# LayerNorm in a hybrid encoder layer: input loaded in two halves that reach the row's end, statistics as one contiguous broadcast from GpSimd's queue, multiply and subtract per block

## Chip, cores and metric

One Trainium2 chip, the same program on 8 cores, each on its own part of the sequence. The metric is device time in microseconds of the slowest core.

## The reference, cut to what matters

Four layers. Each layer takes an RMSNorm, one wide projection (w_in), three head groups beside each other (a convolution group, sliding-window attention, memory attention), each multiplied by a SiLU gate, and one output projection (w_out) that is added to the residual. The change lies in the convolution group:

```python
u = a_val * jax.nn.sigmoid(a_glu)
conv_in = jnp.concatenate([conv_left, u], axis=1)
c = causal_dwconv(conv_in, conv_w, conv_b)             # width 31, 512 channels
c = jax.nn.silu(layer_norm(c, conv_ln_g, conv_ln_b))   # per frame, over the 512 channels
c = c @ w_pw + b_pw
y_a = c * jax.nn.silu(a_gate)
```

with layer_norm as (x - mean) * rsqrt(mean of squares of (x - mean) + eps) * g + b.

## The kernel before, in words

Every engine walks the same list of events, the plan, and does its own part of each. `make_plan` writes it: it runs the big matmuls in a fixed order with a modelled duration, and hangs everything else on it with `at(time, kind, ...)`; the sorted list is the order of instructions on every engine and DMA queue. The time in the plan only orders; the waits on semaphores do the rest. So an instruction that waits holds all that is behind it on its engine.

Big matmuls: "p" (L981) is a tile of the input projection, "o" (L1148, L1153) one of the output projection. A unit is one 128-column block of weights, in three tiles. Weights are loaded from GpSimd's queue (L719) into a ring of six buffers, each load waiting for the last use of the unit six back. Tiles "p" of the gates go through Tanh on ScalarE (L1225) and a product on VectorE (L1439, L1447), which frees the PSUM bank. Beside them run the window attention (S, T, AV: L1041 to L1069, with transposes by DMA from SP, L819) and the memory attention (MS, MT, MA).

The convolution writes its result from `cst` to the DRAM tensor `cd` in a phase-split layout (4096 rows: 512 channels times 8 phases h; columns t, frame = 8t + h), 16 groups of channels, event "Sa". Matmuls with ones collect sum and sum of squares (Sp); LS (L1594 and following), La (ScalarE, Ln and Exp) and Lb (L1606) turn these into `lst`: per frame the mean times rstd, and rstd. The statistics go to DRAM (`ld`) so that they can be read back repeated over 128 partitions.

The LayerNorm itself runs in four quarters k of time. A quarter has w columns t in each of 8 phases (w = 44, 40, 36, 32 in layers 0 to 3), and the last quarter has 2 more. Its events:

- Lb on SP (L877, L878): five stores of the statistics to `ld`.
- LR on SP (L897 to L904): four loads of the input, one for each block c of 128 channels (L897), and two broadcast loads of the statistics (L901). For k = 3 the 2 columns at the end come as transfers of their own: four of input (L899), two of statistics (L904). For k > 0 the loads wait until the quarter before has been used, as there is one buffer.
- L1 on VectorE (L1613, L1615): one multiply by rstd and one subtract over all four blocks. L1613 waits until all loads of the quarter have landed.
- LT: for each block c Tanh (L1305) and Identity (L1307) on ScalarE, then VectorE's (tanh + 1) * v into `cbb` (L1622). One `cbb` buffer: quarter k waits for the projections of k - 1.
- PW: four tiles of the pointwise projection on TensorE (L1132), each drained on VectorE by a product with the gate (L1633). TensorE waits for all four blocks of the quarter.

After the LayerNorm come "ol" (SP, L919: loads of the residual, the first five ahead of the output tiles), and "o". The first output tile waits for the last PW.

In the plan, with tl the time of LS, LR of quarter k stands at tl + 7 + pitch * k, L1 8 later and LT 11.5 later, pitch being at most 24.

Of the kernel before, what the change touches and what calls it, by code (L numbers as in the profile page):

```python
# [13 lines left out]
L = 4  # L14
# [276 lines left out]
def make_plan():  # L291
# [40 lines left out]
    for l in range(L):  # L332
# [141 lines left out]
def build_body(nc, es):  # L474
# [21 lines left out]
    ld = [nc.dram_tensor("ld%d" % l, [16 * (conv_len(l) - 8)], F32).ap() for l in range(L)]  # L496
# [94 lines left out]

    def ln_width(l, k):
        return (conv_len(l) - 10) // 4 + (2 if k == 3 else 0)

    def lnx_of(l, k):
        w = ln_width(l, k)
        return at(za, 11072, 32 * w, F32).rearrange("p (c h t) -> p c h t", c=4, h=8)

    def cbb_of(l, k):
        w = ln_width(l, k)  # L600
        return at(za, 16960, 32 * w, BF16).rearrange("p (c t) -> p c t", c=4)

    def rows_of_ln(l, k):
        w = ln_width(l, k)
        return at(za, 19904, 16 * w, F32).rearrange("p (k h t) -> p k h t", k=2, h=8)
# [16 lines left out]
    ls_ln = sem("ls_ln"); ls_rs = sem("ls_rs"); ls_mr = sem("ls_mr"); ld_st = sem("ld_st"); ln_land = sem("ln_land")  # L622
# [77 lines left out]
    with nc.Block() as block:  # L700

        @block.gpsimd
        def _(e):
# [4 lines left out]
            for ev in plan:  # L708
# [19 lines left out]
                elif kind == "small":  # L728
                    l = ev[1]
                    if l > 0:  # L730
                        e.wait_ge(toe_set, 16 * l)
                        full(e, ("AV", l - 1, "s"))
                        e.wait_ge(ln_sub, 4 * l)
# [11 lines left out]
                elif kind == "mn":  # L745
                    _, l, b = ev
                    e.wait_ge(par_land, 16 * (l + 1))
                    e.wait_ge(m_land, 16 * (2 * (l - 1) + b + 1))
                    for q in range(0, KC, 4):
                        x = stage[0][:, q:q + 4, :]  # L750
                        mm = e.tensor_tensor(out=x, in0=x, in1=par[l % 2][:, 16 + q:20 + q].unsqueeze(2).to_broadcast([128, 4, 128]), op=ALU.mult)
                    mm.then_inc(m_xg, 1)
                elif kind == "p" and ev[2] < 4 and ev[3] == 2:
                    _, l, c, i = ev
                    freed(e, ev)
                    e.tensor_scalar(out=u32[:, c, :], in0=u32[:, c, :], scalar1=0.5, scalar2=None, op0=ALU.mult).then_inc(u32_half, 1)
                elif kind == "wp":
                    l = ev[1]
                    full(e, ("MA", l, mem_tiles(l)[-1]))
                    full(e, ("MA", l, mem_tiles(l)[-2]))  # L760
                    e.dma_start(out=wpw, in_=w_pw_d[l].rearrange("p (m f) -> p m f", m=4)).then_inc(wpw_land, 16)
                elif kind == "Sa":
                    _, l, gp = ev
                    n = conv_len(l) - 4
                    src = cst[r_no[("CV", l, gp)] % 2][:, 0:2 * n].rearrange("p (g t) -> p g t", g=2)
                    if gp == 0:
                        full(e, ("mkv", l, 7))
                    else:
                        e.wait_ge(sq_read, 15 * l + gp)
                    freed(e, ("CV", l, gp))  # L770
                    e.tensor_copy(out=sqc_of(l)[:, 0], in_=src).then_inc(sa_cast, 1)
                elif kind == "hs" and ev[1] == 3:
                    _, l, i, g = ev
                    t0, n = out_tiles(3)[i]
                    y = xf[:, 4 * g + 2:4 * g + 4, t0 - 512:t0 - 512 + n]
                    e.wait_ge(rs_set, 3 * l + i + 1)
                    e.tensor_tensor(out=y, in0=y, in1=acc[:, t0 - 512:t0 - 512 + n].unsqueeze(1).to_broadcast([128, 2, n]), op=ALU.mult).then_inc(y_pool, 1)

        @block.sync
        def _(e):  # L780
            e.dma_start(out=par[0][:], in_=par_d[0]).then_inc(par_land, 16)
            e.dma_start(out=fpar[:], in_=fpar_d).then_inc(fpar_land, 16)
            for ev in plan:
# [87 lines left out]
                elif kind == "Lb":  # L871
                    l = ev[1]
                    n = conv_len(l) - 4
                    e.wait_ge(ls_mr, l + 1)
                    w = ln_width(l, 0)
                    for k in range(4):
                        e.dma_start(out=ld[l][16 * w * k:16 * w * k + 16 * w].rearrange("(k h t) -> h k t", k=2, h=8), in_=lst[:, :, w * k:w * k + w]).then_inc(ld_st, 16)  # L877
                    e.dma_start(out=ld[l][64 * w:64 * w + 32].rearrange("(k h t) -> h k t", k=2, h=8), in_=lst[:, :, n - 2:n]).then_inc(ld_st, 16)  # L878
                elif kind == "LR":
                    _, l, k = ev  # L880
                    n = conv_len(l) - 4
                    if k == 0:
                        full(e, ("LS", l))
                        e.wait_ge(u_st[0], 32 * (l + 1))
                        e.wait_ge(u_st[1], 32 * (l + 1))
# [3 lines left out]
                        full(e, ("MA", l, "s"))  # L889
                        e.wait_ge(ld_st, 80 * (l + 1))  # L890
                    else:
                        e.wait_ge(cbb_set, 16 * l + 4 * k)
                    w = ln_width(l, 0)
                    src = cd[l].rearrange("(c p h) t -> p c h t", c=4, h=8)
                    stat = ld[l][16 * w * k:16 * w * k + 16 * w].rearrange("(k h t) -> k h t", k=2, h=8)
                    for c in range(4):
                        e.dma_start(out=lnx_of(l, k)[:, c, :, 0:w], in_=src[:, c, :, w * k:w * k + w]).then_inc(ln_land, 16)  # L897
                        if k == 3:
                            e.dma_start(out=lnx_of(l, k)[:, c, :, w:w + 2], in_=src[:, c, :, n - 2:n]).then_inc(ln_land, 16)  # L899
                    for r in range(2):  # L900
                        e.dma_start(out=rows_of_ln(l, k)[:, r, :, 0:w], in_=stat[r].unsqueeze(0).to_broadcast([128, 8, w])).then_inc(ln_land, 16)  # L901
                        if k == 3:
                            tail = ld[l][64 * w + 16 * r:64 * w + 16 * r + 16].rearrange("(h t) -> h t", h=8)
                            e.dma_start(out=rows_of_ln(l, k)[:, r, :, w:w + 2], in_=tail.unsqueeze(0).to_broadcast([128, 8, 2])).then_inc(ln_land, 16)  # L904
                elif kind == "ol":
# [258 lines left out]
        def _(e):  # L1164
            for ev in plan:
# [131 lines left out]
                elif kind == "LT":  # L1297
# [5 lines left out]
                    e.wait_ge(ln_sub, 4 * l + k + 1)  # L1303
                    x = lnx_of(l, k)[:, c].rearrange("p h t -> p (h t)")
                    e.activation(out=t[:, 0:n2], in_=x, func=AF.Tanh, bias=d[:, 4 + c:5 + c], scale=d[:, c:c + 1]).then_inc(th_set, 1)  # L1305
# [36 lines left out]
        def _(e):  # L1342
            e.memset(onesD[:], 1.0 / 2048)
            e.memset(onesD32[:], 1.0 / 2048).then_inc(zero_set, 1)
            for ev in plan:
# [243 lines left out]
                elif kind == "LS":  # L1589
                    l = ev[1]  # L1590
                    n = conv_len(l) - 4
                    if l > 0:
                        e.wait_ge(ld_st, 80 * l)
# [13 lines left out]
                elif kind == "L1":  # L1607
                    _, l, k = ev
                    w = ln_width(l, k)
                    e.wait_ge(ln_land, 480 * l + (96 * (k + 1) if k < 3 else 480))  # L1610
                    x = lnx_of(l, k).rearrange("p c h t -> p c (h t)")
                    r = rows_of_ln(l, k).rearrange("p k h t -> p k (h t)")
                    e.tensor_tensor(out=x, in0=x, in1=r[:, 1, :].unsqueeze(1).to_broadcast([128, 4, 8 * w]), op=ALU.mult).then_inc(ln_mul, 1)  # L1613
                    e.wait_ge(ln_mul, 4 * l + k + 1)
                    e.tensor_tensor(out=x, in0=x, in1=r[:, 0, :].unsqueeze(1).to_broadcast([128, 4, 8 * w]), op=ALU.subtract).then_inc(ln_sub, 1)  # L1615
                elif kind == "LT":
                    _, l, k, c = ev
                    w = ln_width(l, k)
                    if c == 0 and k > 0:
                        full(e, ("PW", l, k - 1, 3))  # L1620
                    e.wait_ge(ln_v, lt_no[ev] + 1)
                    e.scalar_tensor_tensor(out=cbb_of(l, k)[:, c, :].rearrange("p (t h) -> p t h", h=8), in0=th[th_no[ev] % 2][:, 0:8 * w].rearrange("p (h t) -> p t h", h=8),  # L1622
                                           scalar=1.0, in1=lnx_of(l, k)[:, c].rearrange("p h t -> p t h"), op0=ALU.add, op1=ALU.mult).then_inc(cbb_set, 1)
                elif kind == "PW":
                    _, l, k, m = ev
                    n = 8 * ln_width(l, k)
# [4 lines left out]
                    c0 = 128 * l + 8 * ln_width(l, 0) * k  # L1631
                    y = gA[:, m, c0:c0 + n]
                    e.scalar_tensor_tensor(out=y, in0=ps[:, 0:n], scalar=bh, in1=y, op0=ALU.add, op1=ALU.mult).then_inc(ps_done(ev), 1)  # L1633
# [28 lines left out]
```

## Time and profile before

| | us |
|---|---|
| median of three runs | 2842.14 |
| the three runs | 2813.95, 2842.14, 2845.69 |
| profiled execution, its own time | 2823.83 |
| its span on the slowest core (core 5) | 2822.3 |
| spans of the eight cores | 2709.6 to 2822.3 |

| engine | busy us on core 5 | share |
|---|---|---|
| TensorE, matmul | 2325.7 | 82% |
| VectorE | 1290.3 | 46% |
| ScalarE | 1021.7 | 36% |
| GpSimd | 272.9 | 10% |

325.06 MB went in 415376 DMA packets, 301472 of them under 512 bytes. TensorE is the busiest engine over the span as a whole; this is an average over stages, and what a stage waits for is read in the stage. The LayerNorm stages are the stretches 450 to 650, 1200 to 1400, 1875 to 2050 and 2515 to 2670.

### The profile page before, as it was taken

Reading aid. Unit: us, or ns where it says so; the run is one execution under the profiler, and the core shown is the slowest. Engines: PE = TensorE matmul, PEld = TensorE weight load, DVE = VectorE, ACT = ScalarE, POOL = GpSimd, SP = SyncE. Lnnn points to the kernel's source line nnn. Section 1 sums busy time; section 2 is a strip of 40 time slices with the busy share of each in tenths; the row PEclk is TensorE's granted clock in tenths of the full one; section 3 lists DMA queues with packets and bytes.
Section 4 is the critical chain, followed back from the end, with each engine's and each line's share of the span. In section 5 each row is a group of like instructions: output and inputs, shape, how many; then the busy total and the mean of one; then the engine's idle time right before and its main releaser. Section 6 shows DMA issues by size and latency. Waiting matters only on the chain.

```text
span 2822.3 us, 47372 instructions; the slowest of 8 cores (2709.6 to 2822.3 us)
## 1 busy us (share of the span) xinstructions
PE 2325.7 (82%) x15104; PEld 1341.1 (48%) x15104; DVE 1290.3 (46%) x2907; ACT 1021.7 (36%) x2966; POOL 272.9 (10%) x414
## 2 busy tenths in 40 slices
PE   4898987848999988868399999978499878877596
PEld 3454543414545555534155555544255555544364
DVE  5333764523353347645234435755234424755335
ACT  6443444312332444433134244443134233433133
POOL 1000110000002001100000200100000300100003
PEclk9999998979999999989699999999799999989798
DMA  8467565443765676655187677754377587654375
GB/s 232 89 95 106 107 112 83 68 69 69 202 179 102 102 120 110 103 78 77 25 196 191 131 118 125 122 93 75 54 178 196 113 97 122 119 95 69 70 153 162
DMA packets 415376, 325.06 MB, mean 115 GB/s; under 512 B 301472, under 2 KB 364320, under 8 KB 412576
## 3 DMA queue, kind: packets, MB, share of 16 engines
q0 software_dynamic: 40672, 136.38, 31.3%
q1 hardware_dynamic: 374464, 185.65, 29.1%
q8 instruction: 129, 2.11, 0.3%
q14 instruction: 111, 0.91, 0.1%
HBM read 355.67 MB, written 61.81 MB: 148 GB/s over the span
## 4 chain that ended last, share of the span: by engine, by line
PE 54%; DMA 15%; DVE 11%; ACT 8%; issue 7%; SPq 4%; DVEq 0%; POOL 0%; ACTq 0%; POOLq 0%
PE ps L981 27%; PE ps L1148 9%; PE ps L1153 9%; DMA za<-ld 6%; DMA hx<-hx 4%; DMA ud<-za 2%; ACT hx L1247 2%; SPq L897 2%; DVE hx L1550 2%; DVE negm L1529 2%; ACT th L1305 1%; DMA za<-ud 1%; PE ps L1107 1%; PE ps L1132 1%; PE ps L1041 1%
## 5 line engine op out<-in xcount | busy, mean ns | idle before, releaser
L981 PE MATMUL ps<-hx,ring 128*128 128x512 bf16 (+9 forms) x7328 | 1391.4, 348 | 97.2 <-DVE gt L1447 69.0
L981 PEld LDWEIGHTS ps<-hx,ring 128*128 128x128 bf16 x7328 | 718.5, 100 | 678.0 <-issue 158.0
L1247 ACT ACTIVATE hx<-ps,negm 128x192 bf16<-128x192 f32 x608 | 250.1, 417 | 471.1 <-DVE negm L1529 470.9
L1148 PE MATMUL ps<-gy,ring 128*128 128x448 bf16 (+4 forms) x1536 | 306.5, 334 | 0.0
L1153 PE MATMUL ps<-gy,ring 128*128 128x512 bf16 (+6 forms) x1536 | 300.3, 337 | 1.8 <-DVE gt L1447 1.8
L1529 DVE TENSOR_REDUCE negm<-ps 128x2 f32<-128x386 f32 (+1 forms) x308 | 168.9, 551 | 200.0 <-PE ps L1048 199.8
L1641 DVE TENSOR_TENSOR za<-ps,za 128x512 f32<-128x512 f32 (+6 forms) x192 | 112.3, 585 | 306.3 <-PE ps L1153 302.4
L1148 PEld LDWEIGHTS ps<-gy,ring 128*128 128x128 bf16 x1536 | 148.0, 97 | 116.3
L1153 PEld LDWEIGHTS ps<-gy,ring 128*128 128x128 bf16 x1536 | 143.6, 98 | 117.1 <-issue 5.6
L1320 ACT ACTIVATE hx<-za,par 128x448 bf16<-128x448 f32 (+4 forms) x144 | 94.2, 654 | 275.8 <-DVE za L1641 275.8
L1225 ACT ACTIVATE th<-ps 128x512 f32<-128x512 f32 (+6 forms) x192 | 97.7, 510 | 246.3 <-PE ps L981 244.8
L719 POOL DMA_DIRECT2D ring<-w_in_r x151 | 81.2, 539 | 1092.3 <-PE ps L981 877.7
L1132 PE MATMUL ps<-za,zb 128*128 128x352 bf16 (+7 forms) x256 | 54.0, 359 | 157.0 <-DVE za L1622 145.6
L1447 DVE SCALAR_TENSOR_TENSOR gt<-th,ps 128x320 bf16<-128x320 f32 (+6 forms) x144 | 83.5, 580 | 197.8 <-ACT th L1225 197.7
L1041 PE MATMUL ps<-biasP_s,identb 128*128 128x386 bf16 x304 | 101.6, 334 | 57.1 <-ACT hx L1247 54.4
L1550 DVE TENSOR_SCALAR hx<-hx,rec 128x192 bf16<-128x192 bf16 (+1 forms) x616 | 117.9, 265 | 9.5 <-DVE rec L1544 0.7
L1247 ACT ACTIVATION_READ_ACCUMULATOR hx<-ps,negm 128x1 f32 x608 | 120.2, 198 | 0.0
L1209 ACT ACTIVATE gy<-ps 128x448 bf16<-128x448 f32 (+4 forms) x96 | 48.7, 508 | 175.6 <-PE ps L981 175.5
L1132 PEld LDWEIGHTS ps<-za,zb 128*128 128x128 bf16 x256 | 26.8, 112 | 178.9 <-issue 166.1
L1650 DVE TENSOR_TENSOR za<-za 128x320 f32<-128x320 f32 (+6 forms) x180 | 108.2, 601 | 5.0 <-ACT za L1331 4.6
L1276 ACT ACTIVATE zb<-ps,mneg 128x256 bf16<-128x256 f32 (+1 forms) x168 | 78.0, 471 | 83.1 <-DVE mneg L1557 83.0
L1613 DVE TENSOR_TENSOR za<-za 128x1408 f32<-128x1408 f32 (+7 forms) x16 | 23.0, 1437 | 181.1 <-DMA za<-ld 181.1
(180 smaller groups left out, 2513.9 us busy)
## 6 DMA issues: line engine op xcount, KB each, us to landing
ring<-w_in_r POOLq DMA_DIRECT2D x152, 512.0 KB, 7.0
ring<-w_out_r POOLq DMA_DIRECT2D x64, 512.0 KB, 6.5
ring<-w_mkv_r POOLq DMA_DIRECT2D x32, 512.0 KB, 7.4
xscr<-za SPq DMA_DIRECT2D x48, 256.0 KB, 3.0
xscr<-za SPq DMA_DIRECT2D x48, 232.0 KB, 6.6
za<-xb SPq DMA_DIRECT2D x8, 1024.0 KB, 12.9
za<-xscr SPq DMA_DIRECT2D x32, 256.0 KB, 6.3
za<-xscr SPq DMA_DIRECT2D x32, 232.0 KB, 5.0
```

What stands on the lines that cost most here:

```text
L981: mm = e.matmul(ps[:, 0:n], lhsT=wt[:, 128 * k:128 * k + 128], rhs=hT[:, k, t0:t0 + n], start=k == 0, stop=k == KC - 1)
L1041: e.matmul(ps[:, 0:386], lhsT=identb[:], rhs=biasP[:, j, :], start=True, stop=False)
L1132: mm = e.matmul(ps[:, 0:n2], lhsT=wpw[:, m, 128 * c:128 * c + 128], rhs=cbb_of(l, k)[:, c, :], start=c == 0, stop=c == 3)
L1148: e.matmul(ps[:, 0:nm], lhsT=w, rhs=y, start=False, stop=False)
L1153: mm = e.matmul(ps[:, 0:n], lhsT=w, rhs=y, start=k == 0, stop=k == KC - 1)
L1225: e.activation(out=t[:, 0:n], in_=ps[:, 0:n], func=AF.Tanh, scale=0.5).then_inc(th_set, 1)
L1247: x = e.activation(out=P[b][:, o:o + 192], in_=ps[:, 1 + 192 * kv:193 + 192 * kv], func=AF.Exp, bias=negm[b][:, q:q + 1], scale=1.0, accum ...
L1320: e.activation(out=hT[:, m, t0:t0 + n], in_=x[:, 0:n], func=AF.Copy, scale=par[(l + 1) % 2][:, m:m + 1])
L1529: e.tensor_reduce(out=m, in_=sc, axis=AX, op=ALU.max, negate=True).then_inc(s_max, 1)
L1550: x = e.tensor_scalar(out=p, in0=p, scalar1=rec[a % 2][:, q:q + 1], scalar2=None, op0=ALU.mult)
L1641: e.tensor_tensor(out=x[:, 0:n], in0=ps[:, 0:n], in1=x[:, 0:n], op=ALU.add).then_inc(ps_done(ev), 1)
L1650: e.tensor_tensor(out=acc[:, a0:a0 + n], in0=acc[:, a0:a0 + n], in1=sqt[r % 2][:, 0:n], op=ALU.add).then_inc(acc_add, 1)
```

## The change

Two halves hf of time instead of four quarters for the loads, and for multiply and subtract; the quarters stay for LT and PW. With q = (conv_len - 10) / 4, half 0 is 2q columns and half 1 is 2q + 6, to the end of the row; six columns instead of two at the end, so four of them are computed and not used, and PW of k = 3 is drained in two pieces. The statistics are stored by two DMAs and loaded by one contiguous broadcast per half, all from GpSimd's queue. The input loads of half 0 no longer wait for the statistics, and those of half 1 wait, block by block, for LT of k = 1. L1 is done per block c. `cbb` has two buffers, so LT of quarter k waits for PW of k - 2. The first "ol" waits for the last LT instead of the last conv group. The input now lies at the start of `za`.

```diff
-        at(tl + 6.0, "Lb", l)
-        tn = tl + 7.0
-        te = start[("o", l, 0, 0)] - 8.0
-        pitch = min((te - (tn + 22)) / 3, 24.0)
+        at(tl + 4.0, "Lb", l)
+        for c in range(4):
+            at(tl + 0.5 + 0.01 * c, "LR", l, 0, c)
+        at(tl + 4.1, "Lr", l, 0)
+        tn = tl + 13.0
+        f = min((start[("o", l, 0, 0)] - 8.0 - tn) / 86.0, 1.0)
+        t_of = [tn + 4.0, tn + 4.0 + 16.0 * f, tn + 56.0 * f, tn + 72.0 * f]
+        for c in range(4):
+            at(tn + 1.5 * c, "L1", l, 0, c)
+            at(t_of[1] + 5.0 + 0.01 * c, "LR", l, 1, c)
+            at(tn + 51.0 * f + 1.5 * c, "L1", l, 1, c)
+        at(t_of[1] + 5.1, "Lr", l, 1)
         for k in range(4):
-            t = tn + k * pitch
-            at(t, "LR", l, k)
-            at(t + 8.0, "L1", l, k)
             for c in range(4):
-                at(t + 11.5 + 1.2 * c, "LT", l, k, c)
-                at(max(t + 18.0, end[("p", l, 11, 2)] + 1.0) + 1.2 * c, "PW", l, k, c)
+                at(t_of[k] + 1.2 * c, "LT", l, k, c)
+                at(max(t_of[k] + 6.5, end[("p", l, 11, 2)] + 1.0) + 1.2 * c, "PW", l, k, c)
...
     def lnx_of(l, hf):
...
+        return at(za, 0, 32 * half_width(l, 1), F32).rearrange("p (c x) -> p c x", c=4)[:, :, 0:8 * w].rearrange("p c (h t) -> p c h t", h=8)
+    def lnq_of(l, k):
+        o = quarter(l) * (k % 2)
+        return lnx_of(l, k // 2)[:, :, :, o:o + ln_width(l, k)]
+    def rows_of_ln(l, hf):
+        return at(za, 12032, 16 * half_width(l, hf), F32)
...
GpSimd:
+                elif kind == "Lb":
+                    e.wait_ge(ls_mr, l + 1)
+                    w = 2 * quarter(l)
+                    e.dma_start(out=ld[l][0:16 * w].rearrange("(k h t) -> h k t", k=2, h=8), in_=lst[:, :, 0:w]).then_inc(ld_st, 16)
+                    e.dma_start(out=ld[l][16 * w:16 * n].rearrange("(k h t) -> h k t", k=2, h=8), in_=lst[:, :, w:n]).then_inc(ld_st, 16)
+                elif kind == "Lr":
+                    if hf == 0:
+                        full(e, ("LS", l))
+                        e.wait_ge(u_st[0], 32 * (l + 1))
+                        e.wait_ge(u_st[1], 32 * (l + 1))
+                        e.wait_ge(ld_st, 32 * (l + 1))
+                        src = ld[l][0:16 * w]
+                    else:
+                        e.wait_ge(ln_sub, 8 * l + 4)
+                        src = ld[l][16 * w:16 * (conv_len(l) - 4)]
+                    e.dma_start(out=rows_of_ln(l, hf), in_=src.unsqueeze(0).to_broadcast([128, 16 * half_width(l, hf)])).then_inc(lr_land, 16)
SP:
+                    if hf == 0 and c == 0:
+                        full(e, ("LS", l))
+                        e.wait_ge(cst_st[0], ring_uses(0, last))
+                        e.wait_ge(cst_st[1], ring_uses(1, last))
+                    elif hf == 1:
+                        e.wait_ge(cbb_set, 16 * l + 5 + c)
+                    w = 2 * quarter(l)
+                    src = cd[l].rearrange("(c p h) t -> p c h t", c=4, h=8)[:, c, :, w * hf:w * hf + half_width(l, hf)]
+                    e.dma_start(out=lnx_of(l, hf)[:, c], in_=src).then_inc(lx_land[c], 16)
...
                     if n_in == 0:
-                        full(e, ("CV", l, 15))
-                    if n_in == 5:
                         e.wait_ge(cbb_set, 16 * (l + 1))
VectorE:
+                    n8 = 8 * half_width(l, hf)
+                    e.wait_ge(lx_land[c], 16 * (2 * l + hf + 1))
+                    e.wait_ge(lr_land, 16 * (2 * l + hf + 1))
+                    e.tensor_tensor(out=x, in0=x, in1=r[:, n8:2 * n8], op=ALU.mult).then_inc(ln_mul, 1)
+                    e.wait_ge(ln_mul, 8 * l + 4 * hf + c + 1)
+                    e.tensor_tensor(out=x, in0=x, in1=r[:, 0:n8], op=ALU.subtract).then_inc(ln_sub, 1)
...
-                    if c == 0 and k > 0:
-                        full(e, ("PW", l, k - 1, 3))
+                    if c == 0 and k >= 2:
+                        full(e, ("PW", l, k - 2, 3))
```

## Rows read from the trace of the kernel before

**Rows 1.** Cores: span and mean granted TensorE clock.

```profile
core 3: 2709.6 us, clock 0.944
core 5: 2822.3 us, clock 0.928
```

**Rows 2.** Waits, core 5, whole span: us in total, times, longest.

```profile
DVE za L1613 <- DMA za<-ld: 181.1, 8, 43.7
```

**Rows 3.** The same wait on core 3.

```profile
DVE za L1613 <- DMA za<-ld: 97.8, 8, 24.3
```

**Rows 4.** Waits, core 5, in 430:660, 1180:1410, 1860:2060 and 2500:2680.

```profile
PE ps L1132 <- DVE za L1622: 64.3, 4, 41.7
DVE za L1613 <- DMA za<-ld: 47.5, 2, 37.0
...
DVE za L1613 <- DMA za<-ld: 58.3, 2, 43.7
PE ps L981 <- DVE gt L1447: 41.2, 1, 41.2
...
PE ps L1132 <- DVE za L1622: 47.5, 4, 38.5
DVE za L1613 <- DMA za<-ld: 41.7, 2, 36.0
...
DVE za L1613 <- DMA za<-ld: 33.6, 2, 27.6
PE ps L981 <- DVE gt L1447: 25.7, 2, 24.7
PE ps L1132 <- DVE za L1622: 20.7, 4, 8.7
```

**Rows 5.** Windows: us; busy of PE, PEld, DVE, ACT, POOL; clock, DMA share, GB/s.

```profile
1345.00:1380.00 35.00, 0.00 (x0) 0.00 (x0) 0.00 (x0) 0.00 (x0) 0.00 (x0) 0.55 0.08 15
1380.00:1400.00 20.00, 13.26 (x47) 5.63 (x48) 11.33 (x17) 6.62 (x12) 0.00 (x0) 0.68 0.10 37
```

**Rows 6.** Chain that ended last, in order of time: start us, us.

```profile
584.82 47.08 DMA za<-ld
...
2517.41 5.10 DMA ld<-lst
```

**Rows 7.** Timeline of SP's issues in layer 0: start us, us.

```profile
452.51 6.75 SPq L897 DMA_DIRECT2D za<-cd  x4
...
584.82 15.73 SPq L904 DMA_DIRECT2D za<-ld  x1
```

**Rows 8.** DMA view of 495:516, 570:580, 600:615, 608:618; last number us to landing.

```profile
za<-ld SPq DMA_DIRECT2D x2, 176.0 KB, 5.7
...
za<-cd SPq DMA_DIRECT2D x4, 8.0 KB, 3.6
...
za<-ld SPq DMA_DIRECT2D x1, 8.0 KB, 47.1
...
q0 software_dynamic: 124, 0.44, 27.8%
q1 hardware_dynamic: 412, 0.00, 1.8%
```

**Rows 9.** Timeline of VectorE, layers 0 and 3: start us, us.

```profile
448.07 0.33 DVE L1606 TENSOR_TENSOR lst<-lst 8x182 f32<-8x182 f32 x1
...
2515.32 0.28 DVE L1606 TENSOR_TENSOR lst<-lst 8x134 f32<-8x134 f32 x1
```

**Rows 10.** Instructions of L1613, layers 0 and 3: ns min/median/max, first start us.

```profile
L1613 DVE TENSOR_TENSOR za<-za x4: 1615/1620/1693, 471.2 to 632.0; 128x1408 f32<-128x1408 f32 x3, 128x1472 f32<-128x1472 f32 x1
...
L1613 DVE TENSOR_TENSOR za<-za x4: 1216/1222/1293, 2531.1 to 2656.2; 128x1024 f32<-128x1024 f32 x3, 128x1088 f32<-128x1088 f32 x1
```

**Rows 11.** Page, DMA issues from GpSimd's queue: KB each, median us to landing.

```profile
ring<-w_in_r POOLq DMA_DIRECT2D x152, 512.0 KB, 7.0
...
kzs<-ckT POOLq DMA_DIRECT2D x8, 16.0 KB, 8.1
```

More of the change, by code:

```diff
@@ L495, in build_body @@
     cd = [nc.dram_tensor("cd%d" % l, [4096, conv_len(l) - 4], F32).ap() for l in range(L)]
-    ld = [nc.dram_tensor("ld%d" % l, [16 * (conv_len(l) - 8)], F32).ap() for l in range(L)]
+    ld = [nc.dram_tensor("ld%d" % l, [16 * (conv_len(l) - 4)], F32).ap() for l in range(L)]
     def sb(name, shape, dt):
@@ L621, in build_body @@
     sq_set = sem("sq_set"); sq_read = sem("sq_read"); ls_step = sem("ls_step"); ls_var = sem("ls_var")
-    ls_ln = sem("ls_ln"); ls_rs = sem("ls_rs"); ls_mr = sem("ls_mr"); ld_st = sem("ld_st"); ln_land = sem("ln_land")
+    ls_ln = sem("ls_ln"); ls_rs = sem("ls_rs"); ls_mr = sem("ls_mr"); ld_st = sem("ld_st"); lr_land = sem("lr_land"); lx_land = [sem("lx_land%d" % c) for c in range(4)]
     ln_mul = sem("ln_mul"); ln_sub = sem("ln_sub"); ln_v = sem("ln_v"); cbb_set = sem("cbb_set"); wpw_land = sem("wpw_land")
@@ L870, in _ @@
                                 in_=cst[r % 2][:, 0:2 * n].rearrange("p (g t) -> p g t", g=2)).then_inc(cst_st[r % 2], 16)
[L871 to L878, printed above, removed]
                 elif kind == "LR":
-                    _, l, k = ev
-                    n = conv_len(l) - 4
-                    if k == 0:
+                    _, l, hf, c = ev
+                    if hf == 0 and c == 0:
                         full(e, ("LS", l))
-                        e.wait_ge(u_st[0], 32 * (l + 1))
-                        e.wait_ge(u_st[1], 32 * (l + 1))
                         last = r_no[("CV", l, 15)] + 1
@@ L888, in _ @@
                         e.wait_ge(cst_st[1], ring_uses(1, last))
[L889 to L904, printed above, removed]
+                    elif hf == 1:
+                        e.wait_ge(cbb_set, 16 * l + 5 + c)
+                    w = 2 * quarter(l)
+                    src = cd[l].rearrange("(c p h) t -> p c h t", c=4, h=8)[:, c, :, w * hf:w * hf + half_width(l, hf)]
+                    e.dma_start(out=lnx_of(l, hf)[:, c], in_=src).then_inc(lx_land[c], 16)
                 elif kind == "ol":
@@ L1302, in _ @@
                     e.wait_ge(der_set, l + 1)
-                    e.wait_ge(ln_sub, 4 * l + k + 1)
-                    x = lnx_of(l, k)[:, c].rearrange("p h t -> p (h t)")
-                    e.activation(out=t[:, 0:n2], in_=x, func=AF.Tanh, bias=d[:, 4 + c:5 + c], scale=d[:, c:c + 1]).then_inc(th_set, 1)
+                    e.wait_ge(ln_sub, 8 * l + 4 * (k // 2) + c + 1)
+                    x = lnq_of(l, k)[:, c]
+                    e.activation(out=t[:, 0:n2].rearrange("p (h t) -> p h t", h=8), in_=x, func=AF.Tanh, bias=d[:, 4 + c:5 + c], scale=d[:, c:c + 1]).then_inc(th_set, 1)
                     e.wait_ge(th_set, ths_no[ev] + 1)
@@ L1592, in _ @@
                     if l > 0:
-                        e.wait_ge(ld_st, 80 * l)
+                        e.wait_ge(ld_st, 32 * l)
                     ps = full(e, ev)
@@ L1607, in _ @@
                 elif kind == "L1":
[L1608 to L1615, printed above, removed]
+                    _, l, hf, c = ev
+                    n8 = 8 * half_width(l, hf)
+                    e.wait_ge(lx_land[c], 16 * (2 * l + hf + 1))
+                    e.wait_ge(lr_land, 16 * (2 * l + hf + 1))
+                    x = lnx_of(l, hf)[:, c].rearrange("p h t -> p (h t)")
+                    r = rows_of_ln(l, hf)
+                    e.tensor_tensor(out=x, in0=x, in1=r[:, n8:2 * n8], op=ALU.mult).then_inc(ln_mul, 1)
+                    e.wait_ge(ln_mul, 8 * l + 4 * hf + c + 1)
+                    e.tensor_tensor(out=x, in0=x, in1=r[:, 0:n8], op=ALU.subtract).then_inc(ln_sub, 1)
                 elif kind == "LT":
```

33 lines of the change are left out of this document (20 added, 13 removed).

## The prediction

> **What bounds the kernel now.** I read the cores first. The spans differ by 4% with the granted clock, and core 3 is the short one [rows 1]. The next view is the list of waits. VectorE sits idle 181.1 us in eight waits at L1613, the first multiply of the LayerNorm, until a DMA into za from ld (the per-frame statistics) has landed [rows 2]. The longest is 43.7 us. On core 3 the same wait is 97.8 us, and its span is 112.7 us shorter [rows 1, 3]: this wait moves the end of the kernel.
>
> Cut by layer, the waits show two kinds [rows 4]. Each stage has two waits at L1613. The longest are 37.0, 43.7, 36.0 and 27.6 us, 144.3 us together, and they belong to the quarter k = 3. The other of each pair is the first load (k = 0): 10.5, 14.6, 5.7 and 6.0 us, 36.8 together. Beside each long one TensorE stands too: 41.7 us at L1132 in layer 0, 41.2 at L981 in layer 1 (it waits for a gate tile that VectorE cannot drain), 38.5 at L1132 in layer 2, and 24.7 plus 8.7 in layer 3. That is 154.8 us of TensorE doing nothing. In the stretch 1345 to 1380 no engine runs and DMA is at 0.08 [rows 5]: so it is no lack of bandwidth. TensorE's granted clock averages 0.55 there (its lower level, 1.2 of 2.4 GHz, is 0.50), after the engine went idle, and it is still 0.68 in 1380 to 1400, when the engine works again.
>
> Why k = 3 is late: the chain names one transfer, issued at 584.82 and landed 47.08 us later [rows 6]. That transfer is L904, the 8 KB tail of the statistics: two frames for each of eight phases, repeated on 128 partitions, so 128 x 8 pieces of 8 bytes, and two of them. The tail of the LayerNorm input (L899) has the same number of 8-byte pieces per transfer and landed in 3.6 us [rows 8]. During the stall the SP queue completes 412 packets in 10 us, about 41 a microsecond, at 1.8% of the 16 engines [rows 8]. 2048 pieces of 8 bytes at 41 a microsecond are 50 us: the two broadcast tails explain the 47 us alone, if their pieces go through one after the other. The broadcasts of k = 1, whose rows are contiguous on both sides, landed in 5.7 us with 22 times the bytes [rows 8].
>
> Here the Trainium skill says otherwise. DMA: Bandwidth & Descriptors, section on why a DMA increments its semaphore by 16, has the number of engines set by the slowest dimension of both sides; 128 for these tails, which would spread them over 16. The row does not show a spread transfer, and I go by the row. By the page's rule the tail would be innocent and the stall would come from something that the change may keep; that outcome, worked out from rows, is the third rival below.
>
> **The change, part by part.**
>
> *Tails removed.* Per layer six transfers go (four of input, two of statistics), and rows end in half 1 instead. With them goes the long wait. What is late next at k = 3 is the ordinary chain of Tanh, Identity and VectorE's product, for which TensorE waits at every quarter's projection: outside the long waits L1132 waited 64.3 - 41.7 = 22.6 us in layer 0, 47.5 - 38.5 = 9.0 in layer 2, 20.7 - 8.7 = 12.0 in layer 3, each over three quarters [rows 4], so some 5 us per quarter. The removal is worth 154.8 - 4 x 5 = 135 us. Bounds: VectorE's own 144.3 - 4 x 9.2 (a wait as long as today's first ones takes its place) = 107, and 154.8.
>
> *Matmuls at the lower clock.* After the stall TensorE restarts below full speed [rows 5]. Four stretches of some 3 us of work cost half of that: 5 us less; bounds 0 and 10.
>
> *Statistics on GpSimd's queue.* Now, from the end of L1606 to the start of L1613 the first load takes 471.2 - 448.4 = 22.8 us in layer 0 and 2531.1 - 2515.6 = 15.5 in layer 3 [rows 9, 10]. It holds five small stores and six loads, one behind the other on SP (6.75 us for issuing the four input loads, the statistics after them) [rows 7]. In the new form SP issues the input loads as soon as the conv results are stored, before the statistics exist. GpSimd issues two stores, waits for them, and issues one broadcast. Its issue of a DMA takes 0.53 us (mean 0.539 for 151 weight loads on the page), the store lands in up to 5.1 us [rows 6], small loads on that queue in 8.1 and 512 KB ones in 7.0 [rows 11]. So 1.1 + 3.5 + 0.5 + 7 = 12 us, bounds 9 and 22; the value taken is that of the larger loads on this queue, since the new one moves 721 KB in layer 0 (128 x 16 x 88 x 4 bytes), in 128 contiguous pieces of 5.6 KB. That is 8 us earlier than now on the mean. L1606 and L1 move forward by 2 us each in the plan, so that cancels. Waits of 10.5, 14.6, 5.7 and 6.0 become 2.5, 6.6, 0 and 0: 28 us less on VectorE. I take 22 for the end, as TensorE has some tiles queued; bounds 0 and 37.
>
> Behind GpSimd's waits stand the weight loads of w_in and, in layers 0 to 2, of w_pw (in layer 3 that one stands ahead). GpSimd would wait some 10 us for the statistics. It issues a weight load six units ahead, and a unit lasts 10 us in this stage, so a load late by 10 us still lands 30 us before use: nothing. The second broadcast waits for subtracts that are then some 20 us old: nothing. If that cover were gone, 10 us a layer.
>
> *SP.* 35 issues per layer become 8, in two places instead of four. The last of them now waits 15.73 us to be issued [rows 7], with the residual loads behind it. The transposes of the attention pass four blocks of issues now and two then. The residual loads (ol) now wait for the last product of LayerNorm, 14 us of plan ahead of the first output tile; they land in about 6 us. I count nothing for either, bounds a gain of 10 and a loss of 10.
>
> *Half 1 of the input.* It may be issued only after the products of k = 1 have read half 0 (block by block), and is used 35f - 9 us of plan later, f being at most 1: 26 us in layers 0 and 1, 20 in layer 3. The stage takes 249 us from the statistics to the first output tile where the plan has 134, so 37 to 48 us of real time, against 8 us of issue [rows 7] and 10 of landing. Hidden, with 20 us to spare.
>
> *Multiply and subtract per block.* 16 instructions of 704 or 752 elements for 8 of 1408 to 1472. From 1620 ns for 1408 elements and 1222 for 1024 [rows 10], an element costs 1.04 ns and an instruction 160 ns. Eight more are 1.3 us a layer, 5 in all; but the first Tanh starts after one block (1.8 us) instead of after all four (3.3), and k = 1 and k = 3 have no multiply in front. Together 0, bounds -6 and +5. The double buffer of the projection's input lets VectorE write k = 1 before the projections of k = 0: nothing now waits for that.
>
> **Sum.** -135 - 5 - 22 = -162 us against the profiled execution's 2823.8. That gives 2662. The profiled execution lies 18 us under the median of the three runs; from the median I get 2680. I forecast **2678 us**.
>
> **The rivals.**
>
> *Half 1 is late.* Its loads land after VectorE comes to them, and a wait as long as today's first one (9.2 us on the mean) stands where the long one stood. For it: the loads wait for products of k = 1, and SP has transposes in front of them. Against: 20 us to spare. It costs 4 x 9.2 = 37 us: 2715.
>
> *Nearly every wait of the stage goes.* With the input there before the statistics and quarters 1 and 3 free of multiplies, the 5 us at most projections shrink too: 12 quarters x 3 us = 36 us: 2642.
>
> *The tail is not the cause.* The serial packets belong to something that stays, and half 1 lands as k = 3 does now. Then only the first waits shrink: 2842 - 25 = 2817. Against it: the arithmetic of 2048 pieces at 41 a microsecond, and a core with idle DMA.
>
> *The new broadcast is not spread (slower).* If GpSimd's queue sends one source row for 128 partitions through one engine, the price is that engine's pace. In the stall that queue moved 0.44 MB with 27.8% of 16 engines in 10 us [rows 8]: 44.5 engine-microseconds, 9.9 KB a microsecond. 721 KB in layer 0 down to 524 KB in layer 3 are 73 to 53 us, mean 63; half 1 takes 68. The first wait grows by 63 - 7 = 56 us, the second by 68 - 47 = 21. Four layers cost 308 us, less the 162 gained: 2842 + 146 = 2988. It decides above 54 us per load, where (T - 7) + (T - 47) in four layers eats the gain and 2% more. For it: the trace has no broadcast on this queue, and it has one transfer that went serially. Against: the contiguous broadcasts of k = 1 landed in 5.7 us.
>
> **Chances.** Forecast 0.59, half 1 late 0.20, more gone 0.12, tail not the cause 0.04, unspread broadcast 0.05. A measurement of this kernel can tell about 2% (57 us) from no change. Below 2785 lie the first three: faster 0.91, same 0.04, slower 0.05. The range for 8 in 10: with the bounds of the terms the forecast case runs from 2680 - (19.8 + 5 + 15 + 10 + 6) = 2624 to 2680 + (28 + 5 + 22 + 10 + 5) = 2750; the two neighbours lie inside or just below, so 2612 to 2752.
>
> **What would show it.** The profile after should have no wait of over 15 us at the new multiply, and no stretch of 30 us without TensorE work between statistics and output. Waits of VectorE for za from ld should fall from 181 to 10 to 40 us. Packets fall from 415,000 to some 348,000: per layer 20,480 input pieces become 8192, and some 4900 of statistics become 256. The statistics load on GpSimd's queue should land in 5 to 10 us. If it needs over 30, the last rival is at work; if the input loads of half 1 end VectorE's wait, the first. I would be wrong above all if the stage after the stall is bound by something the stall now hides, such as the drain of gate tiles by ScalarE and VectorE, which would give back part of the 135.

## The result, and the profile after

The changed kernel takes 2650.39 us (median of four runs, 2641.59 to 2655.88) against 2843.91 before; the ratio is 0.9369, 95% interval 0.9275 to 0.9462. The forecast was 2678, range 2612 to 2752. Ratios and means, here and below, are of undisturbed runs only, and one of the four before (3028.22 us, where the others are 2813.95 to 2845.69) was disturbed, so the ratio is not the quotient of the two medians.

The profiled execution took 2641.59 us, on a span of 2639.7. The page's head, and the DMA line:

```profile
span 2639.7 us, 47272 instructions; the slowest of 8 cores (2603.4 to 2639.7 us)
...
PE 2309.3 (87%) x14984; PEld 1341.8 (51%) x15104; DVE 1303.2 (49%) x2955; ACT 1023.9 (39%) x2966; POOL 281.2 (11%) x430
...
DMA packets 346288, 325.45 MB, mean 123 GB/s; under 512 B 234368, under 2 KB 294208, under 8 KB 343488
```

The busy times have hardly moved; idle time has gone. The waits of the slowest core, core 6 (us in total, times, longest; L1624 is the new multiply, L1633 the product for the projection, L1142 the projection, L1077 and L1051 the window attention):

```profile
PE ps L1142 <- DVE za L1633: 76.7, 15, 9.5
PE ps L1077 <- DMA hx<-hx: 46.1, 11, 15.3
PE ps L1051 <- ACT hx L1257: 33.5, 26, 3.2
...
DVE za L1624 <- DMA za<-ld: 1.9, 1, 1.9
```

VectorE's wait for the statistics, 181.1 us before [rows 2], is 1.9. The same view of before, core 5; the first two lines hold the waits that the prediction counts, the last two it did not use:

```profile
PE ps L1132 <- DVE za L1622: 145.6, 16, 41.7
PE ps L981 <- DVE gt L1447: 69.0, 5, 41.2
PE ps L1067 <- DMA hx<-hx: 62.3, 11, 13.4
PE ps L1041 <- ACT hx L1247: 54.4, 25, 17.6
```

Line by line TensorE's waits fell from 145.6 to 76.7, from 69.0 to nothing that is listed above 1 us, from 62.3 to 46.1 and from 54.4 to 33.5. That is some 175 us, of a span that is 182.6 us shorter. The place shows in the start of each layer's output projection, before and then after (ns min/median/max, then first and last start in us, of layers 0, 1, 2, 3; the windows that they are taken from end early in most cases, at 800 us for example, so the first start is the one to read):

```profile
L1148 PE MATMUL ps<-gy,ring x281: 349/352/379, 686.4 to 799.9; 128*128 128x448 bf16 x97, 128*128 128x512 bf16 x44
...
L1148 PE MATMUL ps<-gy,ring x227: 299/349/379, 1416.7 to 1499.8; 128*128 128x320 bf16 x40, 128*128 128x512 bf16 x38, 128*128 128x448 bf16 x36
...
L1148 PE MATMUL ps<-gy,ring x280: 246/349/379, 2059.3 to 2149.8; 128*128 128x192 bf16 x52, 128*128 128x512 bf16 x44, 128*128 128x448 bf16 x44
...
L1148 PE MATMUL ps<-gy,ring x239: 296/299/326, 2679.4 to 2749.9; 128*128 128x320 bf16 x80, 128*128 128x384 bf16 x40
```

```profile
L1158 PE MATMUL ps<-gy,ring x383: 349/352/379, 643.9 to 800.0; 128*128 128x448 bf16 x128, 128*128 128x512 bf16 x64
...
L1158 PE MATMUL ps<-gy,ring x384: 299/349/379, 1325.3 to 1467.7; 128*128 128x320 bf16 x64, 128*128 128x512 bf16 x64, 128*128 128x448 bf16 x64
...
L1158 PE MATMUL ps<-gy,ring x384: 246/349/379, 1922.6 to 2051.3; 128*128 128x192 bf16 x64, 128*128 128x512 bf16 x64, 128*128 128x448 bf16 x64
...
L1158 PE MATMUL ps<-gy,ring x384: 296/299/326, 2496.6 to 2614.2; 128*128 128x320 bf16 x128, 128*128 128x384 bf16 x64
```

The lead is 42.5, 91.4, 136.7 and 182.8 us: each of the four layers gains 42 to 49 us.

GpSimd's queue in layer 0 (start us, us, and in brackets what GpSimd waited for before it):

```profile
457.07 0.61 POOL L781 DMA_DIRECT2D ld<-lst  x1 [18.27 <-DVE lst L1616]
457.67 0.58 POOL L782 DMA_DIRECT2D ld<-lst  x1
462.03 0.58 POOL L795 DMA_DIRECT2D za<-ld  x1 [3.78 <-DMA ld<-lst]
462.61 0.57 POOL L733 DMA_DIRECT2D ring<-w_in_r  x1
463.37 0.53 POOL L775 DMA_DIRECT2D zb<-w_pw_r  x1 [0.20 <-issue]
```

L1616 makes the statistics; from its end (456.37) to the first multiply (468.43) are 12.1 us, where [rows 9, 10] have 22.8. A weight load does stand behind GpSimd's wait of 18 us; TensorE never waits for a weight above 1 us. The new loads, as the page of DMA issues has them for layer 0:

```profile
za<-cd SPq DMA_DIRECT2D x4, 376.0 KB, 4.4
za<-cd SPq DMA_DIRECT2D x4, 352.0 KB, 6.1
...
za<-ld POOLq DMA_DIRECT2D x1, 752.0 KB, 7.5
za<-ld POOLq DMA_DIRECT2D x1, 704.0 KB, 6.3
```

### The profile page after: what moved, and what is told of

Read it like the earlier page. It is cut to its first block, busy times and chain, and to the rows that moved or that the text cites. A ratio compares the mean times of both kernels' runs of the same rounds, so it can differ in the third digit from the quotient of the medians.

```text
span 2639.7 us, 47272 instructions; the slowest of 8 cores (2603.4 to 2639.7 us)
## 1 busy us (share of the span) xinstructions
PE 2309.3 (87%) x14984; PEld 1341.8 (51%) x15104; DVE 1303.2 (49%) x2955; ACT 1023.9 (39%) x2966; POOL 281.2 (11%) x430
## 2 busy tenths in 40 slices
DMA packets 346288, 325.45 MB, mean 123 GB/s; under 512 B 234368, under 2 KB 294208, under 8 KB 343488
## 3 DMA queue, kind: packets, MB, share of 16 engines
q0 software_dynamic: 42080, 141.60, 33.5%
## 4 chain that ended last, share of the span: by engine, by line
PE 61%; DVE 12%; ACT 9%; DMA 9%; issue 8%; SPq 1%; DVEq 0%; ACTq 0%; POOL 0%; POOLq 0%
PE ps L991 32%; PE ps L1158 10%; PE ps L1163 9%; DMA hx<-hx 4%; ACT hx L1257 2%; DVE negm L1539 2%; DMA ud<-za 2%; DVE hx L1560 2%; PE ps L1142 2%; PE ps L1117 1%; DMA za<-ud 1%; ACT th L1315 1%; PE ps L1005 1%; PE ps L1051 1%; DVE gt L1457 1%
## 5 line engine op out<-in xcount | busy, mean ns | idle before, releaser
L991 PE MATMUL ps<-hx,ring 128*128 128x512 bf16 (+8 forms) x7247 | 1369.1, 346 | 33.2 <-DVE hx L1396 16.9
L1142 PE MATMUL ps<-za,zb 128*128 128x352 bf16 (+7 forms) x256 | 55.1, 359 | 92.5 <-DVE za L1633 76.7
L1051 PE MATMUL ps<-biasP_s,identb 128*128 128x386 bf16 x304 | 101.2, 333 | 36.1 <-ACT hx L1257 33.5
L1521 DVE TENSOR_TENSOR za<-maskJ_s,wc 128x1280 bf16<-128x1280 bf16 x64 | 95.2, 1488 | 0.3 <-issue 0.3
L1341 ACT ACTIVATE za<-za 128x320 f32<-128x320 f32 (+6 forms) x180 | 95.3, 529 | 0.0
```

Source lines behind the costliest of these rows:

```text
L991: mm = e.matmul(ps[:, 0:n], lhsT=wt[:, 128 * k:128 * k + 128], rhs=hT[:, k, t0:t0 + n], start=k == 0, stop=k == KC - 1)
L1051: e.matmul(ps[:, 0:386], lhsT=identb[:], rhs=biasP[:, j, :], start=True, stop=False)
L1142: mm = e.matmul(ps[:, 0:n2], lhsT=wpw[:, m, 128 * c:128 * c + 128], rhs=cbb_of(l, k)[:, c, :], start=c == 0, stop=c == 3)
```

## The experiments

All are ratios to the kernel before, measured in the same group of runs; there are three groups of four kernels, in the order of the table. "Mean" is over two to four runs, with that of the kernel before in the same group in brackets; the ratio was estimated by itself and can differ from the quotient of the two means in the third decimal.

| run | ratio, 95% interval | mean us |
|---|---|---|
| statistics tail joined (on before) | 0.9511, 0.9431 to 0.9591 | 2701 (2839) |
| besides no input tails (on before) | 0.9446, 0.9377 to 0.9515 | 2683 (2839) |
| strided statistics, half 1 | 0.9370, 0.9245 to 0.9496 | 2661 (2839) |
| projections later | 0.9234, 0.9147 to 0.9321 | 2622 (2839) |
| statistics on SP | 0.9458, 0.9377 to 0.9540 | 2669 (2822) |
| cbb in the old order | 0.9393, 0.9317 to 0.9470 | 2651 (2822) |
| four blocks at once | 0.9371, 0.9269 to 0.9473 | 2644 (2822) |
| input after statistics | 0.9441, 0.9354 to 0.9528 | 2664 (2822) |
| strided statistics on SP | 0.9508, 0.9383 to 0.9633 | 2681 (2813) |
| projections and AV later | 0.9180, 0.9106 to 0.9255 | 2585 (2813) |
| SP and late input | 0.9534, 0.9401 to 0.9667 | 2688 (2813) |
| the changed kernel again | 0.9453, 0.9338 to 0.9567 | 2666 (2813) |

The last line is the same kernel as the result. It came out 0.9% higher, and each of the two ratios lies within the other's interval: differences of some 20 us between groups say nothing.

### One part alone: the statistics of the last quarter in one piece

```diff
 (on the kernel before, k = 3; the loads, to which the stores are laid out)
-  out=rows_of_ln(l, k)[:, r, :, 0:w]     in_=stat[r] to [128, 8, w]
-  out=rows_of_ln(l, k)[:, r, :, w:w + 2] in_=tail    to [128, 8, 2]
+  out=rows_of_ln(l, k)[:, r] as (h t)    in_=stat[r] to [128, 8 * (w + 2)]
```

> The kernel before with one edit: the statistics of the last quarter are stored so that its w + 2 columns are contiguous in ld, and loaded by two contiguous broadcasts (w + 2 wide) in place of two strided ones and two 8-byte tails. The input tails (L899) stay, as do quarters, SP's queue and one multiply over four blocks. Theory: the 47 us are the strided broadcasts alone, so the long waits of VectorE at the first multiply (144 us in four) shrink to under 5 us each and the time falls by 120 to 150 us, to some 2700; the first waits (37 us) stay. Rival, the input tails or the number of small packets are the cause: the long waits stay above 20 us and the gain is under 40 us. Rival, queueing by half: a gain of 60 to 80.

Measured: 0.9511, a gain of 138 us of the 2839 in its group (the interval is 116 to 162 us). Its waits, core 2:

```profile
PE ps L1067 <- DMA hx<-hx: 90.4, 18, 17.8
PE ps L1132 <- DVE za L1622: 75.6, 16, 10.2
PE ps L1041 <- ACT hx L1247: 44.4, 26, 9.0
...
DVE za L1613 <- DMA za<-ld: 39.9, 7, 11.3
```

Of the 39.9 us at L1613, 25.8 are the four first loads (36.8 before [rows 4]) and 14.2 three waits at the last quarter, where 144.3 stood. The longest of those is in layer 1 (start us, us, in brackets the wait before it):

```profile
1321.63 1.56 DVE L1613 TENSOR_TENSOR za<-za 128x1344 f32<-128x1344 f32 x1 [9.23 <-DMA za<-ld]
```

So the long waits are gone, though "under 5 us each" missed in layer 1. The joined broadcasts and the input tails, which are still there, land quickly:

```profile
za<-ld SPq DMA_DIRECT2D x2, 184.0 KB, 6.5
...
za<-cd SPq DMA_DIRECT2D x16, 8.0 KB, 5.2
```

TensorE's waits at the projection and at the gate tiles fell by 128 us (145.6 and 69.0 to 75.6 and 10.8), those for the transposes rose by 28, and this execution is 116 us shorter than that of before (2822.3 to 2706.0). The way the last quarter's statistics were loaded thus held most of the gain. The edit joins the two wide broadcasts with the two tails, so it doesn't part those two.

### And the input tails left out

```diff
-  if k == 3:
-      e.dma_start(out=lnx_of(l, k)[:, c, :, w:w + 2], in_=src[:, c, :, n - 2:n])
```

> As the one with the statistics tail joined, and besides the four input tail transfers of the last quarter are left out (the last two columns of each phase, 16 frames, are then computed from stale input). Theory: those tails land in 4 us beside the main loads and cost SP some 4 us of issue per layer, so this is within 10 us of the kernel with only the statistics joined. Rival, the 8-byte pieces of the input matter too: another 20 us or more below it.

Measured: 0.9446, 18 us below the one before it by the means, with intervals that overlap (0.9377 to 0.9515 and 0.9431 to 0.9591). That can't be told from no change, nor from the theory's 10 us or the rival's 20.

### Is it the cut-up destination? Strided broadcasts of half 1, on GpSimd's queue and on SP's

```diff
 (on the changed kernel; wh = half_width(l, 1); once on GpSimd's queue, once on SP's)
-  out=rows_of_ln(l, 1)             in_=src to [128, 16 * wh]
+  for r in range(2):
+      out=dst[:, r, :, 0:wh - 2]   in_=sv[r][:, 0:wh - 2] to [128, 8, wh - 2]
+      out=dst[:, r, :, wh - 2:wh]  in_=sv[r][:, wh - 2:wh] to [128, 8, 2]
```

> The changed kernel with one edit: the statistics of half 1 come from GpSimd's queue in four strided broadcasts (per statistic: 8 runs of w - 2 columns, and 8 runs of 2 columns, on 128 partitions) in place of one contiguous one. Theory, a broadcast whose rows are cut up goes through one piece after the other whatever the queue: 4096 pieces at 41 a microsecond are 100 us after an issue some 45 us of real time ahead, so VectorE waits about 50 us per layer and the time rises by 150 to 220 us, to 2800 to 2870. Rival, the serial pace belongs to SP's queue alone: the pieces are spread, land in under 15 us, and the time is that of the changed kernel within 10 us. Rival, only 8-byte pieces are slow, not cut-up rows: 2048 pieces, 50 us, just hidden, under 30 us slower.

> The changed kernel with two edits: the statistics are stored and loaded from SP's queue, and those of half 1 in four strided broadcasts (w - 2 and 2 columns per run), the same transfers that were spread well on GpSimd's queue. Theory now: a broadcast that is cut up on the destination side goes piece by piece on SP's queue only. Its 4096 pieces need about 100 us at 41 a microsecond, issued some 45 us ahead of use, so VectorE waits 40 to 60 us per layer and the time is 150 to 220 us above the changed kernel, 2800 to 2870. Rival, the slow pace of before came from the company of the other transfers of the last quarter (input tails, residual loads) and not from the queue: within 30 us of the kernel with its statistics on SP, 2670 to 2700.

Both came out against the theory. On GpSimd's queue the ratio is 0.9370, that of the changed kernel; on SP's 0.9508, beside 0.9453 for the changed kernel in the same group. The landings, first on GpSimd's queue, then on SP's:

```profile
za<-ld POOLq DMA_DIRECT2D x2, 368.0 KB, 9.3
...
za<-ld POOLq DMA_DIRECT2D x8, 8.0 KB, 6.8
```

```profile
za<-ld SPq DMA_DIRECT2D x2, 368.0 KB, 5.4
...
za<-ld SPq DMA_DIRECT2D x8, 8.0 KB, 6.0
```

The same 128 x 8 pieces of 8 bytes, into the same kind of cut-up destination, on the same SP queue, land in 6.0 us where L904 took up to 47.1 [rows 8]. So neither the queue, nor the size of the pieces, nor the cut destination makes L904 slow by itself. Two differences remain. One is where they read: L904 reads 16 numbers that lie together, 64 bytes, so 1024 pieces all come from one 64-byte spot, and its second transfer from the 64 bytes behind; here the eight runs lie 376 bytes apart in layer 0, and each spot is read 128 times. The other is company, the rival of the second expectation, whose 2670 to 2700 is what came (2681): before, the two tails stood between input tails and residual loads on SP. Neither was tried by itself.

What the trace of before adds: other transfers were slow at the same time. Four weight loads on GpSimd's queue, issued at 590 to 600 us, took about three times their usual 7.0 and 6.5 us:

```profile
ring<-w_in_r POOLq DMA_DIRECT2D x2, 512.0 KB, 18.4
ring<-w_out_r POOLq DMA_DIRECT2D x2, 512.0 KB, 22.4
```

And SP's packets were not long, but far apart: 412 in 10 us at 1.8% of 16 engines [rows 8] are 7 ns of an engine each. In the strided run on SP, 538 to 540 us, the 8-byte pieces took 9 ns each and came six times as densely:

```profile
q1 hardware_dynamic: 483, 0.00, 13.3%
```

What spaces the packets of L904 is not shown.

### What GpSimd's queue and the early input are worth

```diff
 (statistics on SP: the two branches "Lb" and "Lr" moved from GpSimd's block to SP's)
 (input after statistics:)
-  at(tl + 0.5 + 0.01 * c, "LR", l, 0, c)
+  at(tl + 7.0 + 0.01 * c, "LR", l, 0, c)
```

> The changed kernel with one edit: the statistics are stored and loaded (contiguous broadcasts) from SP's queue, at the same places of the plan. Theory: GpSimd's queue only spares SP four issues of under 1 us and a wait; SP would wait for the statistics with transposes of the attention behind it, 5 to 15 us per layer of delay that the attention partly absorbs: the time is 0 to 20 us above the changed kernel. Rival, the queue is what made the gain: 50 us or more slower.

> The changed kernel with one edit: the input loads of half 0 stand 6.5 us later in the plan, after the statistics, where the kernel before has them. Theory: they need some 15 us from issue of the first to landing of the last, and are then ready about when the statistics are or up to 5 us after; VectorE waits up to 5 us per layer again: 0 to 20 us slower. Rival: the early input loads are what took the first waits (37 us) away: 30 us or more slower.

> The changed kernel with two edits that were run singly: the statistics on SP's queue (2669, 18 above) and the input loads of half 0 behind them (2664 to 2678). What is then left of the change is two halves, the contiguous broadcast, per-block multiply and its places in the plan. Theory, the order on SP is the second part of the gain and both edits cost alone: 2685 to 2710, the time of the kernel before with its statistics tail joined. Rival, they overlap, since either makes the first load late in the same way: 2665 to 2680.

Measured by the means: 18 us for the queue and 13 for the early input, against the mean 2651 of the cbb run in the same group, which stands for the changed kernel there. The intervals (0.9377 to 0.9540, 0.9354 to 0.9528, and 0.9317 to 0.9470 for the cbb run) overlap, so neither is clear of nothing. Both together are 23 us above the changed kernel in their own group: not the sum of 31, though the intervals (0.9401 to 0.9667, and 0.9338 to 0.9567) would allow that, and nothing too. Their ratio, 0.9534, lies beside that of the kernel with only the joined tail (0.9511), as the theory has it. With the statistics on SP VectorE waits no more than with them on GpSimd (1.9 us, too). What grows is the wait for the transposes of the attention (core 5):

```profile
PE ps L1077 <- DMA hx<-hx: 78.3, 14, 17.5
PE ps L1142 <- DVE za L1633: 71.0, 15, 8.5
```

From 46.1 to 78.3 us; SP now waits for the statistics with transposes behind it. With the late input it is 70.1, with both 86.3, with strided statistics on SP 88.8, without the input tails 78.6 and in the kernel with the joined tail 90.4. This wait varies by itself: with statistics on GpSimd and the early input it is 43.5 (cbb in the old order), 54.1 (the changed kernel again), 54.6 (four blocks), 60.5 (projections later) and 72.8 (the strided broadcasts). The six kernels that burden SP lie above most of these and not clear of the highest; and the kernel before, which burdens SP most, has 62.3. So that the 18 and 13 us go there is likely, not shown.

### Two buffers, and multiply per block

```diff
 (cbb in the old order)
-  if c == 0 and k >= 2:  full(e, ("PW", l, k - 2, 3))
+  if c == 0 and k >= 1:  full(e, ("PW", l, k - 1, 3))
 (four blocks at once, at the place of block 0)
-  x = lnx_of(l, hf)[:, c] as (h t)
+  x = lnx_of(l, hf) as c (h t), one multiply and one subtract with the row repeated 4 times
```

> The changed kernel with one edit: the product of quarter k waits for the projections of k - 1 instead of k - 2, as before, so that the second buffer is of no use. Theory: the plan puts 9 us between the projections of k and the products of k + 1, so the wait is over when VectorE comes to it: within 5 us of the changed kernel. Rival: VectorE runs ahead of TensorE there and the double buffer is worth 10 us or more.

> The changed kernel with one edit: multiply and subtract over all four blocks of a half at once, at the place of block 0, so 4 long instructions per layer in place of 16. VectorE is then held for about 3.2 us twice in one piece, and longer: 6.4 us per half. Theory: this work is the same, TensorE's tiles ahead of it wait for VectorE up to 5 us twice per layer: 5 to 30 us slower. Rival: no difference (within 5 us), or a gain, from 12 fewer instructions.

Measured: 0.9393 and 0.9371, both the changed kernel within the interval. No gain of the second buffer or of the division into blocks can be seen here. The first was expected; for the second the theory said 5 to 30 us slower, and its mean is 6 us below the other's.

### Projections, and the attention's second matmul, later

```diff
-  at(max(t_of[k] + 6.5, end[("p", l, 11, 2)] + 1.0) + 1.2 * c, "PW", l, k, c)
+  at(max(t_of[k] + 12.5, end[("p", l, 11, 2)] + 1.0) + 1.2 * c, "PW", l, k, c)
 (and, in the second, the attention's second matmul)
-  at(t3 + 11.5, "AV", l, c)
+  at(t3 + 14.5, "AV", l, c)
```

> The changed kernel with the pointwise projections 6 us later in the plan (12.5 in place of 6.5 after the first Tanh of the quarter). TensorE waits there 76.7 us in 15 waits, about 5 us each, as the chain Tanh, Identity, product needs more time than the plan gives. Theory: with 6 us more of other tiles ahead most of these waits go: 40 to 60 us less than the changed kernel, near 2600. Rival: the tiles put ahead only fill PSUM and wait for the same VectorE and ScalarE, which are busy with the quarter's chain: under 15 us.

> The kernel with the projections 6 us later, and besides the second matmul of the window attention (AV) 3 us later in the plan. TensorE still waits there for the transposes by DMA, 60.5 us in 11 waits. Theory: 3 us of plan are 5 of real time, more than half of the waits go, 20 to 35 us less: near 2590. Rival: the transposes themselves are issued later, as they wait for the AV two items back, so that the wait only moves: within 10 us.

Measured: 0.9234, 39 us below the strided kernel of the same group, which stands for the changed one; these intervals overlap (0.9147 to 0.9321, 0.9245 to 0.9496). With both edits it is 0.9180, 80 us below the changed kernel in its group; against 0.9453 the intervals (0.9106 to 0.9255, 0.9338 to 0.9567) do not meet, so the two edits together are a gain. How much of it is AV's place isn't resolved: 0.9180 and 0.9234 lie within each other's intervals. Waits, first of the one with the projections later, then with both:

```profile
PE ps L1051 <- ACT hx L1257: 68.0, 41, 4.8
PE ps L1077 <- DMA hx<-hx: 60.5, 11, 18.4
...
PE ps L1142 <- DVE za L1633: 2.7, 1, 2.7
```

```profile
PE ps L1051 <- ACT hx L1257: 61.0, 36, 4.3
...
PE ps L1077 <- DMA hx<-hx: 12.5, 3, 10.6
...
PE ps L1142 <- DVE za L1633: 3.2, 1, 3.2
```

The 76.7 us at the projection become 2.7. Half of that comes back as waits for the exponentials of the attention (33.5 to 68.0), and 13.2 us now stand at the projection for VectorE's product with the gate, where 4.7 stood. With AV later the wait for the transposes is 48 us shorter (60.5 to 12.5), below the 43.5 to 72.8 of the kernels above; 18 us of new waits stand at the transposes on TensorE (L1024), so all its waits together are 34 us fewer than with the projections alone.

### The changed kernel again

> The changed kernel itself, as the measure for the three beside it. Expected within 10 us of 2650.

Measured: 2666 by the mean (2655.31 and 2675.82), 16 above the result; the theory's 10 was too narrow.

## Why the prediction came out as it did

**The bound.** Right: VectorE's wait for the statistics set the end, and loading the last quarter's statistics in one piece brought 138 us.

**Tails removed, 135 us, and the clock, 5.** The two terms are one in the run with the joined tail: 138 us (116 to 162) for 140. That it is so close has luck in it: the waits that the step names fell by 128 us there, and another kind rose by 28. The remainder of 5 us per projection that the step left standing is there too: 76.7 us in 15 waits.

**First loads, 22 us; SP, nothing.** This is the step that looks too small. The changed kernel gained 182.6 us of span where the sum had 162, and with 138 for the tails (2839 to 2701) the rest is 40 us by the means of that group (2701 to 2661, the strided kernel standing for the changed one) instead of 22; the two intervals overlap (0.9431 to 0.9591, 0.9245 to 0.9496), so 22 isn't excluded. The chain itself was sized well: 12.1 us from L1616 to the first multiply in layer 0, the one layer in which VectorE still waited, where the sum had 12. (The prediction's "8 us earlier on the mean" should read 7: 22.8 and 15.5 are 19.2 on the mean.) But the waits that I expected to remain (2.5, 6.6, 0 and 0) came to 1.9 in all. For SP the sum counted nothing, with a bound of 10: by the means, moving statistics off SP is worth 18 us and issuing the input early 13, neither clear of noise. What seems to move with them is the wait for transposes, which the prediction named and set at nothing. The waits for exponentials (54.4 to 33.5, longest 17.6 to 3.2) were not counted by themselves; the longest of before, 17.6 us in layer 1, ends at 1228.8, 6 us after VectorE's first wait of 14.6 us there.

**Why the tail was slow.** The transfer named is the one that ended the wait. The arithmetic, 2048 pieces at 41 a microsecond, gives 50 us, and from the issue of the first tail (581.52) to the landing of the second (631.90) there are 50.4; but the pace was not even. In layer 0 the first tail landed after 13.0 us, the wide broadcast behind it after 22.8 (5.7 for those of k = 1), and only the second tail, with 27 us left to itself, went at about 41. The reason I hinted at, contiguous rows on both sides or not, was not it: the runs with strided broadcasts show cut-up destinations at full pace on both queues. The Trainium skill's DMA: Bandwidth & Descriptors (why a DMA increments its semaphore by 16) would spread such a transfer over 16 engines; the 6.0 us of the strided run fit that better than one piece after the other (25 us at 41 a microsecond), and no row here counts engines for L904. Its slow pace stays open; reads of one spot and the company of other transfers are the differences that are left.

**GpSimd, half 1, multiply per block, double buffer.** Right in size as far as the runs can tell: all nothing. GpSimd issues each DMA in 0.53 to 0.61 us and lands the statistics in 4.6 to 7.5. Half 1 is never late: the wait at L1624 is 1.9 us over all. 346,288 packets were counted where 348,000 were expected.

**The rivals.** "Nearly every wait of the stage goes" gave 2642, nearer to 2650 than the forecast, but by a mechanism that didn't happen: the projection's waits stayed at 5 us. The unspread broadcast did not appear; half 1 was not late; the last quarter's statistics loads, tail included, were the cause. What I said would show the forecast right (no wait over 15 us at the multiply, no stretch of 30 us without TensorE) is in the trace. The stretch 1345 to 1380, empty before [rows 5], falls in layer 1's output projection now:

```profile
1345.00:1380.00 35.00, 34.84 (x218) 19.12 (x220) 13.57 (x24) 12.84 (x24) 2.12 (x4) 1.00 0.80 210
```

## What to carry to other kernels

When an engine waits for a DMA while the DMA engines are idle, look at every transfer in the group, the smallest too, and compute its packets per microsecond: here the last to land was one of 8 KB, and storing and loading that quarter's statistics in one piece freed 138 us. A wait on an in-order queue may also be charged to the work behind it: look for what else that queue issues (here transposes) before costing the wait at nothing. Once a stall is gone, a wait of 5 us that repeats 15 times is the next thing, and moving the waiting instruction 6 us later in the order took it away.

## What the runs showed of the hardware

- Of two broadcasts of 64 bytes each to 128 partitions in 1024 8-byte pieces, the first took 12.2 to 26.2 us in the four layers and the second 28.9 to 47.1; the same number of 8-byte pieces read from eight runs (376 bytes apart in layer 0) took 6.0 us on SP's queue and 6.8 on GpSimd's, in the median.
- During the second of them the engines were nearly idle (1.8% for that queue, 7 ns a packet), and 512 KB loads on the other queue took 18.4 and 22.4 us instead of 7.0 and 6.5.
- One row of 5.5 KB broadcast to 128 partitions (704 KB in all) from GpSimd's queue landed in 6.3 us, from SP's in 4.5.
- One multiply over four blocks, its row repeated by the access pattern, or four multiplies of one block each made no difference to the kernel (0.9371 against 0.9393 for the nearest kernel of the same group).
